# Expert stage of a decoder trunk: fp32 sub-blocks of 32 rows in four column strips, in place of split-precision blocks of 128

## The chip, the cores and the metric

One core of a Trainium2 chip runs the whole program. The metric is the device time in microseconds (us) of one execution; the kernel before was run three times. The profile is of one further execution. TensorE (PE in the profile) multiplies, VectorE is DVE, ScalarE is ACT, GpSimd is POOL, SyncE is SP.

## What is computed

Two layers. Each has a mixing half (a recurrent group and an attention group behind one input projection, merged by one output projection and normalised) and an expert half. The change touches the expert half alone. For 512 tokens of width 1024 a router chooses one group of four experts and in it the best two of four; there are 16 experts. From the reference, cut:

```
def moe_ffn(x2, router_w, router_bias, w_exp_gate, w_exp_up, w_exp_down):
    ...
    expert_idx, gates = route(x2, router_w, router_bias)
    ...
    def expert_block(args):
        xb, e = args
        hb = jax.nn.silu(xb @ w_exp_gate[e]) * (xb @ w_exp_up[e])
        return hb @ w_exp_down[e]
    ...
    return jax.ops.segment_sum(y_sorted * g_sorted[:, None], tok, num_segments=n_tok)
```

Gate and up are 1024 x 512 for each expert, down is 512 x 1024, all in fp32: 6 MB of weights for each expert, 96 MB for each layer. A token's result is the sum of its two experts' rows, weighted with the router's gates; then `x <- LayerNorm(alpha * x + f)`.

## The kernel before, in words

All of it is written out by hand: five engines, each with its own program, tied by semaphores. `due(name, n)` is the wait for the n-th signal of that name in this layer.

**Mixing half.** Weights come as chunks of 512 KB into a ring of four (`raw_a`). ScalarE rounds each to a 32-bit reduced form (`hi_a`, L696), VectorE subtracts to get the rest (`lo_a`, L991), and TensorE multiplies hi by hi, hi by lo and lo by hi (`mm3`, L380 to L382), three fast passes in place of one full fp32 multiplication. Small fp32 multiplications (scores, L481 and L482) are done directly.

**Routing.** VectorE counts for each token its place within its experts (`pre`), the number of 128-row blocks of each expert (`nb`), and the destination row (`idx`). The rows of the first block don't wait for the trip through memory: VectorE builds a selection matrix (`choose`, L1263) and TensorE multiplies it with `x` (L626). All other rows are scattered by POOL into the scratch buffer `xbuf` (eight indirect DMAs, L1428), which SP has filled with constants in the first layer. TensorE runs idle transposes in between (`filler`, L551).

**Expert stage.** Two nested loops on every engine: over the 16 experts, and over the blocks of the expert (a number read from `nblk`). In one turn TensorE multiplies gate and up for the block (48 matmuls of 512 columns through `mm3`), turns the next block's rows (eight transposes, L604), does the down projection of the block before (24 matmuls), and turns the product `hb` (four transposes, L648). ScalarE: rounding of the ring's twelve chunks (L886), the Silu (L914), rounding of rows (L890, L892) and of `ht` (L927), output evacuation (L899, L900). VectorE: the subtraction for each of twelve chunks (L1286), the product (L1332), the lower parts of rows. The ring holds one expert in raw, hi and lo form. SP reloads a pair of chunks (1024 KB) when both have been split (`land`, L328): order of SP's work is order of its program. POOL fetches the next block's rows (L1455) and stores the results (L1452), cut to 32, 64, 96 or 128 rows by the filled count; before the first fetch it waits for the whole scatter. The first load of expert 1's weights waits for the scatter too, and is issued in the same moment as the fetch of the second block's rows (L1432).

**After it.** When all stores have landed, POOL gathers both rows of each token (L1490), VectorE adds them to `x` (L1364), and the second LayerNorm follows.

## Time and profile before

| | us |
|---|---|
| median of three runs | 1258.54 |
| lowest, highest | 1257.52, 1261.98 |
| the profiled execution | 1260.19 |
| its span, first to last instruction | 1258.6 |
| mean granted TensorE clock | 0.949 |

The span is cut on the page into 40 slices of 31.5 us; slices 10 to 19 and 30 to 38 are the expert stages of the two layers. A group of instructions is given with its line in the kernel, its engine, what it writes and reads, its shape and count, total busy time and the mean duration of one. A matmul's duration includes the way through the array; the distance from one to the next is shorter. In the chain of waits, a piece's second number is the time it adds to the chain. An fp32 matmul appears as two records. A granted clock of 1.00 is 2.4 GHz, 0.50 is 1.2 GHz.

### The profile page before, as it was taken

Reading aid. Unit: us, or ns where it says so; the run is one execution under the profiler, and the core shown is the slowest. Engines: PE = TensorE matmul, PEld = TensorE weight load, DVE = VectorE, ACT = ScalarE, POOL = GpSimd, SP = SyncE. Lnnn points to the kernel's source line nnn. Section 1 sums busy time; section 2 is a strip of 40 time slices with the busy share of each in tenths; the row PEclk is TensorE's granted clock in tenths of the full one; section 3 lists DMA queues with packets and bytes.
Section 4 is the critical chain, followed back from the end, with each engine's and each line's share of the span. In section 5 each row is a group of like instructions: output and inputs, shape, how many; then the busy total and the mean of one; then the engine's idle time right before and its main releaser. Section 6 shows DMA issues by size and latency. Waiting matters only on the chain.

```text
span 1258.6 us, 17713 instructions
## 1 busy us (share of the span) xinstructions
PE 1114.3 (89%) x5264; PEld 902.4 (72%) x5265; DVE 936.4 (74%) x1204; ACT 808.8 (64%) x1053; POOL 148.3 (12%) x142
## 2 busy tenths in 40 slices
PE   7999989996999999997189999899979999999940
PEld 6877666885788888886068776668857888888830
DVE  5358475688899999995753674847888999999736
ACT  4334754363899999994232356543639999999721
POOL 0200010002000000000712000110210000000026
PEclk9999999997999999999579999999989999999985
DMA  9942111138999999976412220211599999999643
GB/s 361 357 140 76 46 64 70 67 148 347 357 395 384 406 394 390 392 292 223 182 54 98 76 76 34 67 67 68 205 358 371 401 394 396 398 408 398 254 129 131
DMA packets 55191, 298.14 MB, mean 237 GB/s; under 512 B 6896, under 2 KB 7152, under 8 KB 30064
## 3 DMA queue, kind: packets, MB, share of 16 engines
q1 hardware_dynamic: 44208, 259.36, 53.8%
q0 software_dynamic: 10944, 38.28, 8.5%
q8 instruction: 22, 0.36, 0.1%
q14 instruction: 17, 0.14, 0.0%
HBM read 263.54 MB, written 34.08 MB: 236 GB/s over the span
## 4 chain that ended last, share of the span: by engine, by line
PE 76%; DVE 10%; DMA 4%; ACT 4%; issue 3%; POOL 3%; POOLq 0%; ACTq 0%; SPq 0%; DVEq 0%
PE bank L380 22%; PE bank L382 21%; PE bank L381 21%; PE bank L604 2%; DVE x L1364 2%; POOL xbuf L1428 2%; PE bank L490 1%; DMA raw_a<-we_in 1%; DMA xg<-xbuf 1%; PE bank L566 1%; PE bank L648 1%; DMA yg<-xbuf,small 1%; PE bank L482 1%; PE bank L481 1%; DVE xc L1113 1%
## 5 line engine op out<-in xcount | busy, mean ns | idle before, releaser
L1286 DVE TENSOR_TENSOR lo_b<-raw_b,hi_b 128x1024 fp32r<-128x1024 f32 x240 | 280.3, 1217 | 30.6 <-ACT hi_b L886 30.2
L886 ACT ACTIVATE hi_b<-raw_b 128x1024 fp32r<-128x1024 f32 x240 | 237.6, 1055 | 2.7 <-PE bank L382 2.7
L1286 DVE TENSOR_TENSOR lo_a<-raw_a,hi_a 128x1024 fp32r<-128x1024 f32 x120 | 138.9, 1219 | 8.3 <-ACT hi_a L886 8.1
L696 ACT ACTIVATE hi_a<-raw_a 128x1024 fp32r<-128x1024 f32 (+1 forms) x62 | 61.6, 999 | 112.6 <-PE bank L382 112.6
L886 ACT ACTIVATE hi_a<-raw_a 128x1024 fp32r<-128x1024 f32 x120 | 117.2, 1048 | 0.3
L380 PE MATMUL bank<-hi_a,xb_hi 128*128 128x512 f32 x256 | 105.4, 412 | 9.2 <-DVE xb_lo L1292 4.9
L380 PE MATMUL bank<-xt_hi,hi_a 128*128 128x512 f32 x272 | 108.7, 400 | 3.8 <-DVE xt_lo L976 3.8
L382 PE MATMUL bank<-xt_hi,lo_a 128*128 128x512 f32 x272 | 107.1, 394 | 0.0
L381 PE MATMUL bank<-xt_lo,hi_a 128*128 128x512 f32 x272 | 107.0, 394 | 0.0
L380 PE MATMUL bank<-hi_b,ht_hi 128*128 128x512 f32 x256 | 102.7, 401 | 1.7 <-ACT yb L900 1.7
L382 PE MATMUL bank<-hi_a,xb_lo 128*128 128x512 f32 x256 | 102.0, 398 | 0.0
L381 PE MATMUL bank<-lo_a,xb_hi 128*128 128x512 f32 x256 | 101.7, 397 | 0.0
L382 PE MATMUL bank<-hi_b,ht_lo 128*128 128x512 f32 x256 | 100.1, 391 | 0.0
L381 PE MATMUL bank<-lo_b,ht_hi 128*128 128x512 f32 x256 | 99.7, 389 | 0.0
L382 PE MATMUL bank<-hi_b,xb_lo 128*128 128x512 f32 x256 | 99.7, 389 | 0.0
L380 PE MATMUL bank<-hi_b,xb_hi 128*128 128x512 f32 x256 | 99.6, 389 | 0.0
L381 PE MATMUL bank<-lo_b,xb_hi 128*128 128x512 f32 x256 | 99.6, 389 | 0.0
L991 DVE TENSOR_TENSOR lo_a<-raw_a,hi_a 128x1024 fp32r<-128x1024 f32 (+1 forms) x62 | 71.3, 1152 | 18.2 <-ACT hi_a L696 18.2
L380 PEld LDWEIGHTS bank<-hi_a,xb_hi 128*128 128x128 f32 x256 | 49.5, 194 | 20.2 <-DVE xb_lo L1292 5.7
L380 PEld LDWEIGHTS bank<-xt_hi,hi_a 128*128 128x128 f32 x272 | 52.0, 191 | 15.7 <-DVE lo_a L969 2.9
L380 PE MATMUL bank<-hi_a,n_hi 128*128 128x512 f32 x144 | 60.3, 419 | 1.7 <-ACT v L740 1.7
L381 PEld LDWEIGHTS bank<-xt_lo,hi_a 128*128 128x128 f32 x272 | 52.0, 191 | 11.1 <-issue 0.5
(254 smaller groups left out, 2318.9 us busy)
## 6 DMA issues: line engine op xcount, KB each, us to landing
raw_b<-we_in SPq DMA_DIRECT2D x128, 1024.0 KB, 7.8
raw_a<-we_in SPq DMA_DIRECT2D x64, 1024.0 KB, 8.0
raw_a<-wm_in SPq DMA_DIRECT2D x54, 512.0 KB, 4.3
xbuf<-cst SPq DMA_DIRECT2D x25, 512.0 KB, 7.3
xbuf<-yb POOLq DMA_DIRECT2D x17, 384.0 KB, 7.0
raw_a<-wm_in SPq DMA_DIRECT2D x16, 384.0 KB, 3.0
xg<-xbuf POOLq DMA_DIRECT2D x16, 384.0 KB, 8.3
lnbc<-ln_in SPq DMA_DIRECT2D x4, 1024.0 KB, 7.7
```

The costliest lines, as they stand in the source:

```text
L380: nc.tensor.matmul(o, wh, mh, start=first, stop=False)
L381: nc.tensor.matmul(o, wh, ml, start=False, stop=False)
L382: return nc.tensor.matmul(o, wl, mh, start=False, stop=last)
L481: nc.tensor.matmul(o[:, 0:w], q[:, h, i * P:w], kn[:, h, 0:w], start=True, stop=False)
L482: nc.tensor.matmul(o[:, 0:w], q[:, HEADS + h, i * P:w], kr[:, 0:w], start=False, stop=False)
L604: m = nc.tensor.transpose(bank[2 + half][:, c % 4 * P:(c % 4 + 1) * P], xg[:, c * P:(c + 1) * P], ident)
L696: nc.scalar.activation(hi(n % RA)[:, 0:w], raw(n % RA)[:, 0:w], ACT.Copy).then_inc(S["a_hi"], 1)
L886: nc.scalar.activation(hi(j), raw(j), ACT.Copy).then_inc(w_hi[j], 1)
L991: nc.vector.tensor_tensor(lo(n % RA)[:, 0:w], raw(n % RA)[:, 0:w], f(hi(n % RA)[:, 0:w]), ALU.subtract).then_inc(S["a_lo"], 1)
L1286: nc.vector.tensor_tensor(lo(j), raw(j), f(hi(j)), ALU.subtract).then_inc(w_lo[j], 1)
L1364: link(nc.vector.scalar_tensor_tensor(out=x[:, i, :], in0=yg[:, 2 * i + k, :], scalar=gate[:, k * TT + i:k * TT + i + 1], in1=x[:, i, :], ...
L1428: pool.indirect_dma_start(out=xrows, out_offset=bass.IndirectOffsetOnAxis(ap=idx[:, c:c + 1], axis=0), in_=x[:, i, :], in_offset=None).the ...
```

## The change

- The expert weights are used as fp32, without hi and lo parts. The 144 KB of ring space hold three experts (`ring`, `chunk`); every expert's pairs have semaphores of their own (`landed`).
- Blocks have 32 rows (`SUB`). `nb` is the rounded-up number of them, at least one. The scratch buffer is 13 fills of 128 rows instead of 25.
- TensorE takes the 32 rows as the stationary side, 32 columns wide, and the weights as the moving side, 256 columns (`WIDE`) at a time. Four such matmuls write the partition groups 0, 32, 64 and 96 of one bank, that is, four column strips of the array: for gate and up two strips each, for down the four quarters of the output.
- Rows travel folded: 32 rows of 1024 become 128 partitions of 256, in pieces of 1 KB. Two sub-blocks (0 and 1) come by selection matrices; the third is fetched by SP, later ones by ScalarE, one at a time, into four slots (`fetch`); results leave through four slots too (`store`). POOL copies a slot to `xs`, from which TensorE turns it.
- TensorE signals a freed buffer with a small transpose (`freed`), twice for each expert.
- The loop over the experts is written out; the loop over an expert's sub-blocks is a real one.
- SP loads expert 0 and the down half of expert 1 during attention, expert 1's gate and up after the output projection, and holds expert 2 until the scatter has landed. Later experts wait for the release of the third one before them.
- The idle transposes ahead of the last down projection go (`filler(7, 16)`); POOL clears the unused half of `hb` ahead of the scatter.

The diff, cut to its core (`...` where lines are left out):

```
-MAX_BLOCKS = N_EXP - 1 + SEQ * 2 // P
+SUB = 32
+LANES = P // SUB
+WIDE = D // LANES
+DEEP = 3
+MAX_SUBS = N_EXP - 1 + SEQ * 2 // SUB
+ROUNDER = float(2 ** 23)
+FILLS = (MAX_SUBS + 3 + LANES - 1) // LANES
+GATE_UP = (0, 2, 1, 3)
...
+        ring = at(34, "ring", [P, DEEP * RING, CH])
...
+        xg = at(179, "xg", [P, 4, WIDE])
+        xt = at(183, "xt", [P, 2, LANES, SUB])
+        ht = at(184, "ht", [P, 2, 2, SUB])
+        sg = at(185, "sg", [P, WIDE])
+        hb = at(186, "hb", [P, WIDE])
+        yb = at(187, "yb", [P, 4, WIDE])
+        choose = at(191, "choose", [P, 2, TT, SUB])
+        xs = at(192, "xs", [P, WIDE])
...
-                        if ly == 0 and n < RA + (MAX_BLOCKS + 3) // 2:
-                            for b in range(2 * (n - RA), min(2 * (n - RA) + 2, MAX_BLOCKS + 2)):
-                                sp.dma_start(xbuf[b], cst[:, 0:D]).then_inc(filled, 16)
+                        if ly == 0 and n < RA + (FILLS + 1) // 2:
+                            for b in range(2 * (n - RA), min(2 * (n - RA) + 2, FILLS)):
+                                sp.dma_start(xrows[b * P:(b + 1) * P, :], cst[:, 0:D]).then_inc(filled, 16)
...
+                    def load(e, pairs):
+
+                        for t in pairs:
+                            first = (DEEP - 1 - e % DEEP) * RING + 2 * t
+                            sp.dma_start(ring[:, first:first + 2, :], a["we"][ly, e, t].rearrange("p (c n) -> p c n", c=2)).then_inc(pair_in[e % DEEP][t], 16)
+
+                    sp.wait_ge(*due("pv", HEADS))
+                    sp.wait_ge(*due("nrm_l", QT + KT + LT))
+                    load(0, GATE_UP)
+                    load(0, (4, 5))
+                    sp.wait_ge(*due("nrm_l", sum(SQ_GROUPS)))
+                    load(1, (4, 5))
                     sp.wait_ge(*due("a_lo", N_CHUNK))
...
                     sp.wait_ge(*due("opd", 2 + TT))
-                    for t in range(RA // 2, PAIRS):
...
+                    load(1, GATE_UP)
                     sp.wait_ge(scat, 16 * 2 * TT * (ly + 1))
-                    for t in range(PAIRS):
...
+                    sp.dma_start(xg[:, 2:3, :], lanes(xbuf[2:3])).then_inc(S["first_in"], 16)
+                    load(2, GATE_UP)
+                    load(2, (4, 5))
+                    for e in range(DEEP, N_EXP):
+                        sp.wait_ge(*due("gu_free", e - DEEP + 1))
+                        load(e, GATE_UP)
+                        sp.wait_ge(*due("dn_free", e - DEEP + 1))
+                        load(e, (4, 5))
                     if ly < DEPTH - 1:
+                        sp.wait_ge(*due("gu_free", N_EXP - 1))
                         for n in range(RA):
-                            sp.wait_ge(w_lo[n], N_EXP * (ly + 1) + 1)
                             sp.dma_start(raw(n), a["wm"][ly + 1, n]).then_inc(pre_in[n], 16)
                     sp.wait_ge(*due("lnb", TT))
                     sp.dma_start(lnbc[:, :, :], a["ln"][ly, 1].partition_broadcast(P)).then_inc(S["ln2_in"], 16)
@@ -365,12 +361,11 @@
...
+                    def pick_rows(which):
+
+                        for i in range(TT):
+                            for j in range(LANES):
+                                m = nc.tensor.matmul(bank[3][j * SUB:(j + 1) * SUB, 0:WIDE], choose[:, which, i, :], x[:, i, j * WIDE:(j + 1) * WIDE], start=(i == 0), stop=(i == TT - 1))
+                        m.then_inc(S["xrd"], 1)
+
+                    def turn_x(rows):
+                        for c in range(2):
+                            m = nc.tensor.transpose(bank[2][:, c * P:(c + 1) * P], rows[:, c * P:(c + 1) * P], ident)
+                        m.then_inc(S["xbt"], 1)
+
+                    def turn_next():
+                        pe.wait_ge(S["xcp"], gc)
+                        turn_x(xs)
+                        pe.reg_add(gc, gc, 1)
+
+                    def freed(name):
+                        nc.tensor.transpose(bank[7][0:SUB, 0:SUB], ident[0:SUB, 0:SUB], ident[0:SUB, 0:SUB]).then_inc(S[name], 1)
+
+                    def gate_up(e):
+
+                        for k in range(DT):
+                            if k % 4 == 0:
+                                pe.wait_ge(*landed(ly, e, k // 4))
+                                pe.wait_ge(*landed(ly, e, 2 + k // 4))
+                            for j in range(LANES):
+                                c0 = k % 2 * F_EXP + j % 2 * WIDE
+                                m = nc.tensor.matmul(bank[0][j * SUB:(j + 1) * SUB, 0:WIDE], xt[:, k % 2, k // 2, :], chunk(e, 4 * (1 - j // 2) + k // 2)[:, c0:c0 + WIDE], start=(k == 0), stop=(k == DT - 1))
+                        m.then_inc(S["gud"], 1)
...
+                    def down(e):
 
                         pe.wait_ge(S["yevd"], gd)
-                        pe.wait_ge(S["htl"], gd)
...
+                        pe.wait_ge(S["hth"], gd)
+                        for t in range(FT):
+                            if t % 2 == 0:
+                                pe.wait_ge(*landed(ly, e, 4 + t // 2))
+                            for j in range(LANES):
+                                m = nc.tensor.matmul(bank[5][j * SUB:(j + 1) * SUB, 0:WIDE], ht[:, t % 2, t // 2, :], chunk(e, 8 + t)[:, j * WIDE:(j + 1) * WIDE], start=(t == 0), stop=(t == FT - 1))
+                        m.then_inc(S["yd"], 1)
                         pe.reg_add(gd, gd, 1)
...
+                    pick_rows(0)
+                    pe.wait_ge(*due("xgd", 1))
+                    turn_x(xg[:, 0, :])
                     pe.wait_ge(*due("nbd", 1))
-                    with pe.Fori(0, N_EXP) as e:
-                        blocks = pe.value_load(nblk[0:1, bass.ds(e, 1)], min_val=1, max_val=TT)
-                        with pe.Fori(0, blocks):
+                    pe.wait_ge(*due("hbz", 1))
+                    for e in range(N_EXP):
+                        blocks = pe.value_load(nblk[0:1, e:e + 1], min_val=1, max_val=SEQ // SUB)
+                        with pe.Fori(0, blocks) as b:
                             pe.wait_ge(S["xbl"], gx)
...
+                            if e:
+                                with pe.If(b < 1):
+                                    freed("gu_free")
+                            gate_up(e)
+                            if e == 0:
+                                with pe.If(b < 1):
+                                    pe.wait_ge(*due("chosen1", 1))
+                                    pick_rows(1)
+                                    pe.wait_ge(*due("xgd", 2))
+                                    turn_x(xg[:, 1, :])
+                                with pe.If(b > 0):
+                                    turn_next()
+                            else:
+                                turn_next()
+                            if e:
+                                with pe.If(b < 1):
+                                    down(e - 1)
+                                    freed("dn_free")
+                            with pe.If(b > 0):
+                                down(e)
                             pe.wait_ge(S["hbd"], g)
-                            for c in range(FT):
+                            for c in range(2):
                                 m = nc.tensor.transpose(bank[4][:, c * P:(c + 1) * P], hb[:, c * P:(c + 1) * P], ident)
                             m.then_inc(S["htt"], 1)
                             pe.reg_add(g, g, 1)
                             pe.reg_add(gx, gx, 1)
...
+                    freed("gu_free")
+                    down(N_EXP - 1)
+                    freed("dn_free")
...
-                    filler(7, 16)
-                    down()
...
+                    def fetch():
+
+                        act.wait_ge(xg_in, x_goal)
+                        act.dma_start(xg[:, bass.ds(act.snap(xslot, min_val=0, max_val=3), 1), :], lanes(xbuf[bass.ds(act.snap(xrow, min_val=0, max_val=MAX_SUBS + 2), 1)])).then_inc(xg_in, 16)
...
+                    def store():
+
+                        act.wait_ge(S["yevd"], gy)
+                        act.wait_ge(yst, y_goal)
+                        act.dma_start(lanes(xbuf[bass.ds(act.snap(yrow, min_val=0, max_val=MAX_SUBS - 1), 1)]), yb[:, bass.ds(act.snap(yslot, min_val=0, max_val=3), 1), :]).then_inc(yst, 16)
...
+                    act.wait_ge(*due("xrd", 1))
+                    nc.scalar.activation(xg[:, 0, :], bank[3][:, 0:WIDE], ACT.Copy).then_inc(S["xgd"], 1)
+                    act.reg_add(gt, g, ly)
+                    act.wait_ge(S["xbt"], gt)
+                    nc.scalar.activation(xt[:, :, :, :], bank[2][:, 0:WIDE].rearrange("p (k j r) -> p k j r", k=2, r=SUB), ACT.Copy).then_inc(S["xbl"], 1)
                     act.wait_ge(*due("nbd", 1))
-                    with act.Fori(0, N_EXP) as e:
...
+                    for e in range(N_EXP):
+                        blocks = act.value_load(nblk[0:1, e:e + 1], min_val=1, max_val=SEQ // SUB)
                         with act.Fori(0, blocks) as b:
...
+                            act.wait_ge(S["gud"], g)
+                            nc.scalar.activation(sg[0:2 * SUB, :], bank[0][2 * SUB:P, 0:WIDE], ACT.Silu).then_inc(S["sgs"], 1)
+                            if e == 0:
+                                act.wait_ge(scat, 16 * 2 * TT * (ly + 1))
+                            fetch()
+                            if e == 0:
+                                with act.If(b > 0):
+                                    store()
+                            else:
+                                store()
+                            act.reg_add(g, g, 1)
+                    store()
+                    act.wait_ge(xg_in, x_goal)
+                    act.wait_ge(yst, y_goal)
+                    nc.scalar.activation(lbias[0:N_EXP, :], lbias[0:N_EXP, :], ACT.Copy).then_inc(S["allst"], 1)
...
-                    link(nc.vector.tensor_scalar(nb, cnt, float(P), 1.0, ALU.is_gt, ALU.add))
-                    for k in range(2, TT):
-                        link(nc.vector.scalar_tensor_tensor(out=nb, in0=cnt, scalar=float(k * P), in1=nb, op0=ALU.is_gt, op1=ALU.add))
+                    link(nc.vector.tensor_scalar(nb, cnt, SUB / 2 - 0.5, 1.0 / SUB, ALU.add, ALU.mult))
+                    link(nc.vector.tensor_scalar(nb, nb, ROUNDER, None, ALU.add))
+                    link(nc.vector.tensor_scalar(nb, nb, -ROUNDER, 1.0, ALU.add, ALU.max))
...
+                    for i in range(TT):
+                        m = nc.vector.tensor_scalar(choose[:, 1, i, :], iota[:, SUB:2 * SUB], dstk[:, i:i + 1], None, ALU.is_equal)
+                    link(m)
+                    for i in range(TT):
+                        m = nc.vector.scalar_tensor_tensor(out=choose[:, 1, i, :], in0=iota[:, SUB:2 * SUB], scalar=dstk[:, TT + i:TT + i + 1], in1=choose[:, 1, i, :], op0=ALU.is_equal, op1=ALU.add)
+                    m.then_inc(S["chosen1"], 1)
...
+                    def take_y():
+
+                        dve.wait_ge(S["yd"], gy)
+                        dve.wait_ge(yst, y_goal)
+                        nc.vector.tensor_copy(yb[:, bass.ds(dve.snap(yslot, min_val=0, max_val=3), 1), :].rearrange("p o n -> p (o n)"), bank[5][:, 0:WIDE]).then_inc(S["yevd"], 1)
+                        dve.reg_add(gy, gy, 1)
+                        dve.reg_add(y_goal, y_goal, 16)
```

## Rows read from the trace of the kernel before

**Rows 1.** The page: busy us (share) xinstructions, then DMA share by slice.
```profile
PE 1114.3 (89%) x5264; PEld 902.4 (72%) x5265; DVE 936.4 (74%) x1204; ACT 808.8 (64%) x1053; POOL 148.3 (12%) x142
...
DMA  9942111138999999976412220211599999999643
```

**Rows 2.** Stretches: length, busy PE, PEld, DVE, ACT, POOL, then PEclk, DMA share, GB/s.
```profile
304.00:310.00 6.00, 3.72 (x14) 3.25 (x15) 3.65 (x4) 4.44 (x6) 0.55 (x1) 0.50 1.01 423
310.00:316.00 6.00, 6.00 (x18) 4.62 (x17) 6.00 (x7) 4.80 (x6) 0.00 (x0) 0.60 1.01 348
345.00:400.00 55.00, 55.00 (x265) 45.80 (x264) 50.68 (x50) 53.41 (x63) 3.13 (x6) 1.00 1.01 394
```

**Rows 3.** The chain that ended last: start us, length us, what.
```profile
275.72 1.11 DVE choose L1263 x4
...
295.64 8.47 DMA xg<-xbuf
...
504.43 0.87 PE bank L604 x8
...
522.17 0.87 PE bank L604 x8
...
593.28 3.25 DMA xbuf<-yb
...
899.95 1.11 DVE choose L1263 x4
...
1214.28 2.83 DMA xbuf<-yb
```

**Rows 4.** The same chain at the stage's two ends, in narrower stretches.
```profile
587.11 0.23 PE bank L380
...
597.46 1.32 POOL yg L1490
...
1218.02 1.01 POOL yg L1490
```

**Rows 5.** Groups by form: xcount, busy us, mean ns, idle before.
```profile
L1286 DVE TENSOR_TENSOR lo_b<-raw_b,hi_b 128x1024 fp32r<-128x1024 f32 x240 | 280.3, 1217 | 30.6 <-ACT hi_b L886 30.2
L886 ACT ACTIVATE hi_b<-raw_b 128x1024 fp32r<-128x1024 f32 x240 | 237.6, 1055 | 2.7 <-PE bank L382 2.7
...
L1332 DVE TENSOR_TENSOR hb<-bank,sg 128x512 f32<-128x512 f32 x32 | 21.9, 684 | 12.0 <-PE bank L382 12.0
...
L1408 POOL TENSOR_TENSOR acc<-sq 128x512 f32<-128x512 f32 x8 | 12.8, 1597 | 304.3 <-ACT sq L707 304.3
...
L481 PE MATMUL bank<-kn,q 128*128 128x512 f32 x16 | 8.2, 593 | 0.0
...
L481 PE MATMUL bank<-kn,q 128*128 128x256 f32 x16 | 4.8, 383 | 0.0
```

**Rows 6.** DMA issues of the whole span: xcount, KB each, us to landing.
```profile
xbuf<-yb POOLq DMA_DIRECT2D x17, 384.0 KB, 7.0
...
xg<-xbuf POOLq DMA_DIRECT2D x16, 384.0 KB, 8.3
...
xbuf<-yb POOLq DMA_DIRECT2D x14, 256.0 KB, 6.2
xg<-xbuf POOLq DMA_DIRECT2D x12, 256.0 KB, 7.3
...
xg<-xbuf POOLq DMA_DIRECT2D x4, 128.0 KB, 2.4
...
xbuf<-yb POOLq DMA_DIRECT2D x1, 128.0 KB, 5.3
```

**Rows 7.** Timeline, weight loads of line 587: four together, then the first alone.
```profile
268.89 0.32 PEld L587 LDWEIGHTS bank<-cst,scores_t 16*128 16x128 f32 x4 [0.17 <-ACT scores_t L862]
...
268.89 0.14 PEld L587 LDWEIGHTS bank<-cst,scores_t 16*128 16x128 f32 x1 [0.17 <-ACT scores_t L862]
```

**Rows 8.** Timeline of SP, expert weights around the scatter.
```profile
295.37 0.81 SPq L328 DMA_DIRECT2D raw_a<-we_in  x2
```

More of the change, by code:

```diff
@@ L297, in _ @@
                 sp.dma_start(rb[:, :], a["rb"][:, :]).then_inc(init, 16)
-                one, two = sp.alloc_register("sp_one"), sp.alloc_register("sp_two")
                 sp.wait_ge(cst_in, 16)
@@ L623, in _ @@
                     pe.wait_ge(*due("chosen", 1))
-                    for c in range(DT):
-                        for i in range(TT):
-                            m = nc.tensor.matmul(bank[2 + c // 4][:, c % 4 * P:(c % 4 + 1) * P], x[:, i, c * P:(c + 1) * P], choose[:, i, :], start=(i == 0), stop=(i == TT - 1))
-                        if c % 4 == 3:
-                            m.then_inc((S["xbt"], S["hbt"])[c // 4], 1)
+                    pick_rows(0)
+                    pe.wait_ge(*due("xgd", 1))
@@ L868, in _ @@
                     transposed_out(1)
-                    upper_0(range(0, 1))
                     normalise(0, 3)
@@ L1295, in _ @@
-                    lower_0(range(0, 2))
-                    lower_x()
-                    lower_0(range(2, 8))
-                    link(nc.vector.tensor_scalar(blk0, iota[:, 0:N_BLK], float(P), None, ALU.mult))
-                    link(tt(cnt, cnt, first[:, 0:N_EXP], ALU.add))
-                    mine, before = by_exp[:, 0], by_exp[:, 1]
-                    ends = cnt.unsqueeze(1).to_broadcast([P, N_BLK, N_EXP])
-                    starts = first[:, 0:N_EXP].unsqueeze(1).to_broadcast([P, N_BLK, N_EXP])
@@ new lines, in _ @@
+                    pool.reg_mov(slot, 2)
+                    for e in range(N_EXP):
+                        blocks = pool.value_load(nblk[0:1, e:e + 1], min_val=1, max_val=SEQ // SUB)
+                        with pool.Fori(0, blocks) as b:
+                            if e == 0:
+                                with pool.If(b > 0):
+                                    take_rows()
+                            else:
+                                take_rows()
+                    pool.reg_add(gt, gt, 2)
```

343 lines of the change are left out of this document (83 added, 260 removed).

## The prediction

> **What bounds the kernel now.** I read the page of the profile first: TensorE is busy 89% of the span, VectorE 74%, ScalarE 64% [rows 1]. Then the stretches: from 345 to 400 us TensorE is busy all the time at the full clock (1.00, the level of 2.4 GHz), and the DMA engines have a busy share of 1.01 at 394 GB/s [rows 2]. So in the expert stage two limits stand on each other. The chain of waits says which one ends last: every 17.73 us the same eight transposes of line 604 return (504.43, 522.17), and between them only matmuls of lines 380 to 382, 0.23 us apart [rows 3, 4]. One period is one expert, whose block never holds more than 128 rows: 72 x 0.2275 + 12 x 0.109 = 17.7 us. TensorE sets the pace. The DMA side needs nearly the same: 6.29 MB of weights and, from the sizes of the row transfers, 0.66 MB of rows for each expert; 6.95 MB at 394 GB/s are 17.6 us.
>
> What the change touches runs from the four selection operations (L1263, at 275.72 and 899.95) to the issue of the first gather (L1490, at 597.46 and 1218.02): 321.7 and 318.1 us [rows 3, 4], 639.8 of the 1258.6 us span. The rest of both layers keeps its operations. I take it as unchanged: expert 0's loads start earlier in a stretch of attention where DMA is mostly idle (the low digits of the page's DMA line [rows 1]), and their completion is not what the old stage waited for first.
>
> **What it removes.** The splits of the weights: on ScalarE 240 copies of 1.05 us and on VectorE 240 subtractions of 1.22 us for two thirds of the ring, and half as many for the rest [rows 5]. None is on the steady path, so by itself this gives nothing; it matters because the ring can then hold three experts instead of one. It also removes the padding. The stores were cut to multiples of 32 rows (384 KB = 3 x 32 rows), so their sizes count the new sub-blocks: 17 x 3 + 14 x 2 + 1 = 80 [rows 6], 40 in each layer.
>
> **What a sub-block costs TensorE.** Gate and up are 8 x 4, down 4 x 4 fp32 matmuls of 256 columns with 32-column weights. An fp32 matmul is two records. Their durations are 593 ns for 512 columns and 383 for 256: 210 ns for 256 columns of streaming, 170 fixed [rows 5]. So a sub-block is 48 matmuls, 96 passes of 0.21 us. What the old trace doesn't show is two matmuls in different column strips at once. The bounds: no overlap, 96 x 0.21 = 20.2 us; four at once, 24 x 0.21 = 5.0 us. Issue doesn't stand in the way of four: four pairs of load and matmul of line 587 go out in 0.32 us, the last load lasting 0.14, so one pair takes about 0.06 us [rows 7], just above the 0.053 that four strips want. (At 0.06 flat, 96 pairs would be 5.8 us.) I take four at once, at 0.227 us each, the distance at which the present series runs (0.23 in rows, 17.73 us over its period), not 0.21: 24 x 0.227 = 5.45 us.
>
> To that come four transposes at 0.109 us = 0.44 (the eight of line 604 take 0.87 in the chain), and four changes between strips and the whole array. A change that lets the array run empty costs at least the fixed 0.17 us and a weight load that isn't hidden; 0.25 each, 1.0 together (bounds 0, as the old switches between transposes and matmuls show next to none, and 4 x 0.4). The loop's own turn 0.2. **7.1 us per sub-block**, bounds 5.5 and 8.0 with four strips at work. The Trainium skill, TensorEngine Tiling (Array Packing), section Key Properties, says that changing the tiling mode, not just the tile, drains TensorE; no row here shows such a change, and without that rule the pace would be 6.1 us and the stage DMA-bound.
>
> The other engines fit under 7.1 us: VectorE four copies or products of 256 columns (the 512-column product takes 0.68), ScalarE one Silu of 256 columns and two DMA issues, POOL one copy of 256 columns (a 512-column addition takes 1.6) [rows 5]. The 12 of 25 fills of the scratch buffer that go ran beside the first layer's projection, behind TensorE: nothing. POOL's new clearing of `hb` ahead of the scatter is under 0.5 us and is not charged. The small transposes that report a freed buffer: 30 in a layer at 0.13 = 4 us.
>
> **The start.** After 275.72: selection 0.8, 16 gathering matmuls in strips 2.0, two evacuations and two transposes with their latencies 2.0: gate and up of sub-block 0 begin after 4.8 us, at 280.5 (before: 285.94). The second gather adds 2.6. Then a new wait: gate and up of sub-block 1 end near 292, but the rows of sub-block 2 come through the scattered buffer. The scatter has landed at 295.37, when SP issued the next expert's loads [rows 8]; the 128 KB fetch, now issued ahead of the held weights, lands some 3.2 us later (2.4 is the median of the 128 KB fetches, 5.3 the one store under load) [rows 6], POOL copies 0.8: 299.4. Wait: 7.6 us. In the old kernel a wait of 8 us for the same cause (8.47 us for 512 KB behind the weights [rows 3]) left the clock at 0.50 and 0.60 for some 6 us [rows 2]; I charge 3.
>
> **Weights.** Experts 0 and 1 are resident; the third is held until 295.37. Its gate and up half lands after 4.2 MB, some 10.5 us, at 306. It is wanted at 314 or later. From there 17.6 us an expert against 2.5 x 7.1 = 17.8: hidden, barely. If the pace were faster, weights would be what is late next.
>
> **The end.** The last down projection is in the forty; after it evacuation 0.6, one store 2.8 to 3.25 [rows 3], a ScalarE copy and the issue of the gather 1.2: 5.1 us.
>
> **Sum.** T = 4.8 + 40 x 7.1 + 2.6 + 7.6 + 3 + 4 + 5.1 = 311.1 us. Against 321.7 and 318.1: 10.6 + 7.0 = 17.6 us less. The profiled execution took 1260.19 us (span 1258.6 and 1.6 around it) and gives 1242.6; it lies 1.65 above the median of 1258.54, so **1241 us**. Every 0.1 us of pace is 8 us of time; the break-even is 7.1 + 17.6/80 = 7.32 us.
>
> **Rivals.**
> 1. *DMA sets the pace* (6.3 us per sub-block or less). For: the share of 1.01. T = 19.65 (275.72 to 295.37) + 14 x 17.6 + 11 for what is left of the last expert + 5.1 = 282; twice that is 75 less: 1183. At the 423 GB/s of a stretch with weights alone [rows 2] DMA would need 266 and TensorE at 6.1 needs 271; the larger decides: 1160.
> 2. *The row fetches set the pace*, the case on the slow side. ScalarE issues a fetch only when the one before has landed, and its Silu stands behind that wait in program order. Transfers under load landed in 7.3 us (256 KB), 8.3 (384 KB) and 5.3 (128 KB) [rows 6]; the new ones have 128 packets of 1 KB, more than the 64 to 96 of the old ones, and share their queue with the stores. For it: more packets landed later. Against: the one 128 KB transfer under load. It decides above 7.32 us. At 7.9 us: T = 316 + 27.1 = 343, +46: 1305; at 8.3, 1337.
> 3. *Two strips at once.* The two passes of one fp32 matmul use the same strip and must follow each other. If matmuls start strictly in order, the next strip's first pass can start only with the second pass of this one, so never more than two run: 48 x 0.227 = 10.9, pace 12.5 us, T = 527: 1673. The Trainium skill, TensorE: Matmul & The Clock Gate, section Part 3, says that matmuls start and end in strict program order; the trace agrees as far as it goes, its matmuls standing in order 0.23 us apart [rows 4]. Against it: that the passes are queued per strip isn't excluded by any row.
> 4. *No overlap at all* (the change doesn't do what it says), or the half clock throughout: 20.2 + 1.6 = 22 us, T about 907: 2430.
>
> **Chances.** Forecast 0.44 (pace 6.6 to 7.7, own range 1201 to 1289; of it 0.27 faster, 0.10 same, 0.07 slower), DMA 0.16 (faster), fetches 0.22 (0.21 slower, 0.01 same), two strips 0.13, no overlap 0.05. Faster by over 0.5% (what a measurement of this kernel can tell from no change) 0.43, within it 0.11, slower 0.46. The likeliest single case is on the fast side, though the slow ones weigh more together. The range takes the first three, 0.82: from 1160 to 1337.
>
> **What would show it.** Right: matmul starts of neighbouring strips overlapping, some 96 in 5.5 us; from one Silu to the next 7.1 us; one idle stretch of TensorE near 292 to 299 for the fetched rows; DMA share just under 1 in the stage; expert waits near nothing. Wrong: Silu spacing of 8 with ScalarE waiting on the fetch (rival 2), TensorE waiting for weights (rival 1), passes never more than two deep (rival 3), each pass 0.21 us after the last (rival 4), or a granted clock of 0.5 in mid-stage. A gap at each change of form much longer than 0.25 us would upset the pace without any rival.

## The result, and the profile after

The changed kernel takes **1443.28 us** (median of 4 runs, 1439.02 to 1449.54) against 1259.62 (4 runs, 1257.52 to 1261.98): a ratio of 1.146, 95% interval [1.141, 1.151]. The forecast was 1241, its range 1160 to 1337. The profiled execution took 1439.02 us, its span is 1437.2.

The page after: busy time by engine, the DMA line in fortieths of the span, then the DMA queues with packets and MB.

```profile
PE 1101.9 (77%) x10612; PEld 711.5 (50%) x10612; DVE 518.0 (36%) x1007; ACT 299.9 (21%) x503; POOL 139.8 (10%) x154
...
DMA  9422025587866857753413211255976667577614
...
q1 hardware_dynamic: 42744, 253.33, 45.6%
q10 hardware_dynamic: 21120, 20.97, 4.4%
```

VectorE and ScalarE are relieved as the change intends (74% and 64% before [rows 1]), but TensorE fell from 89% to 77% of a longer span and the DMA digits from 9 to 5 to 8. Nothing is the bound by throughput any more, so something is the bound by waiting. The stretches (length, busy time by engine, granted clock, DMA share, GB/s), and the share of the chain that ended last, say what:

```profile
345.00:400.00 55.00, 35.94 (x442) 17.97 (x438) 5.30 (x16) 1.79 (x5) 1.66 (x5) 0.81 0.74 291
```

```profile
DMA xbuf<-yb 26%; DMA xg<-xbuf 13%; PE bank L625 8%; PE bank L375 6%; PE bank L377 6%; PE bank L376 6%; PE bank L636 3%; DVE x L1333 2%; PE bank L485 1%; DMA yg<-xbuf,small 1%; PE bank L673 1%; POOL xbuf L1393 1%; PE bank L476 1%; PE bank L
```

Where before TensorE was busy 55.0 of 55 us at 394 GB/s [rows 2], it is busy 35.9 now, at 291 GB/s, and 39% of the chain is two transfers of 128 KB: the store of results (`xbuf<-yb`) and the fetch of scattered rows (`xg<-xbuf`). The chain itself (start us, length us, what), early in the stage and at its end:

```profile
292.54 11.30 DMA xg<-xbuf
...
305.17 22.64 DMA xbuf<-yb
...
330.10 12.57 DMA xg<-xbuf
```

```profile
676.37 3.86 DMA xbuf<-yb
680.49 3.33 DMA xbuf<-yb
684.69 0.99 POOL yg L1424
```

A fetch alone takes 11.3 to 12.6 us while weights flow; a store that stands in its queue behind a fetch issued just ahead of it takes twice that, 22.64. Many others lie between, at 15 to 19 us. At the stage's end, when the weights are in, the same stores take 3.3 to 3.9. Before, transfers of 256 and 384 KB under full load landed in 6.2 to 8.3 us [rows 6]. Who stands behind them is in the waits of ScalarE (us in total, times, longest):

```profile
ACT sg L921 <- DMA xbuf<-yb: 352.4, 27, 24.3
ACT sg L921 <- PE bank L625: 283.3, 45, 8.6
...
ACT sg L921 <- DMA xg<-xbuf: 84.6, 5, 21.9
```

`ACT sg L921` is the Silu. It needs only the gate sums of TensorE (L625), but in ScalarE's program it stands behind the fetch and the store of the step before, each of which waits until its predecessor has landed (L889, L899).

The stage, measured as the prediction measured it, from the four selections to the issue of the first gather, runs from 273.29 to 684.69 and from 988.32 to 1399.44: 411.4 and 411.1 us, where 311.1 was forecast (before 321.7 and 318.1 [rows 3, 4]). The missing 100 us a layer over 40 sub-blocks are 2.5 us each: the mean step takes about 9.6 us, not 7.1. It is a mean of two kinds of step: in the timeline after, Silu starts lie 5.57 and 6.33 us apart (399.74, 405.31, 411.64) where no landing is late, and 7 to 25 us where one is.

TensorE's own part, which carried most of the forecast's doubt, is seen in the same timeline:

```profile
401.59 3.66 PE L625 MATMUL bank<-ring,xt 128*32 128x256 f32 x64 [0.46 <-issue]
...
405.18 0.20 PEld L606 LDWEIGHTS bank<-cst,xs 128*128 128x128 f32 x2 [0.41 <-issue]
405.18 0.44 PE L606 MATMUL bank<-cst,xs 128*128 128x128 f32 x2
405.31 0.38 ACT L921 ACTIVATE sg<-bank 64x256 f32<-64x256 f32 x1 [5.19 <-PE bank L625]
...
405.55 1.93 PE L636 MATMUL bank<-ring,ht 128*32 128x256 f32 x32
...
452.08 6.34 PE L625 MATMUL bank<-ring,xt 128*32 128x256 f32 x64 [0.17 <-issue]
```

64 passes of 256 columns in 3.66 us are 57 ns each: four strips at once, where one pass alone streams for 0.21 us [rows 5]. The last line is a price of a long wait: the same 64 passes take 6.34 us after an idle stretch, where the granted clock is 0.50, the lower level:

```profile
452.00:457.00 5.00, 4.92 (x48) 2.76 (x52) 0.23 (x1) 0.00 (x0) 0.00 (x0) 0.50 0.18 56
```

### The profile page after: what moved, and what is told of

The parts are those of the page before. It is cut to its first block, busy times and chain, and to the rows that moved or that the text cites. A ratio compares the mean times of both kernels' runs of the same rounds, so it can differ in the third digit from the quotient of the medians.

```text
span 1437.2 us, 27133 instructions
## 1 busy us (share of the span) xinstructions
PE 1101.9 (77%) x10612; PEld 711.5 (50%) x10612; DVE 518.0 (36%) x1007; ACT 299.9 (21%) x503; POOL 139.8 (10%) x154
## 3 DMA queue, kind: packets, MB, share of 16 engines
q10 hardware_dynamic: 21120, 20.97, 4.4%
## 4 chain that ended last, share of the span: by engine, by line
DMA 41%; PE 36%; issue 10%; DVE 8%; ACT 2%; POOL 1%; ACTq 1%; POOLq 0%; DVEq 0%; SPq 0%
DMA xbuf<-yb 26%; DMA xg<-xbuf 13%; PE bank L625 8%; PE bank L375 6%; PE bank L377 6%; PE bank L376 6%; PE bank L636 3%; DVE x L1333 2%; PE bank L485 1%; DMA yg<-xbuf,small 1%; PE bank L673 1%; POOL xbuf L1393 1%; PE bank L476 1%; PE bank L477 1%; DMA xbuf<-x,small 1%
## 5 line engine op out<-in xcount | busy, mean ns | idle before, releaser
L625 PE MATMUL bank<-ring,xt 128*32 128x256 f32 x5120 | 337.2, 422 | 5.8 <-issue 4.1
L1303 DVE TENSOR_TENSOR hb<-bank,sg 64x256 f32<-64x256 f32 x80 | 33.3, 417 | 616.8 <-ACT sg L921 616.8
L625 PEld LDWEIGHTS bank<-ring,xt 128*32 128x32 f32 x5120 | 181.3, 121 | 136.4 <-issue 56.5
L921 ACT ACTIVATE sg<-bank 64x256 f32<-64x256 f32 x80 | 30.4, 380 | 720.4 <-DMA xbuf<-yb 352.4
L636 PE MATMUL bank<-ring,ht 128*32 128x256 f32 x2560 | 171.6, 414 | 1.2 <-DVE yb L1290 0.8
L673 PE MATMUL bank<-cst,hb 128*128 128x128 f32 x160 | 40.6, 342 | 129.0 <-DVE hb L1303 128.8
L636 PEld LDWEIGHTS bank<-ring,ht 128*32 128x32 f32 x2560 | 80.6, 117 | 65.9 <-issue 29.6
L606 PE MATMUL bank<-cst,xs 128*128 128x128 f32 x156 | 36.4, 318 | 73.5 <-POOL xs L1401 73.5
L606 PEld LDWEIGHTS bank<-cst,xs 128*128 128x128 f32 x156 | 16.4, 147 | 106.4 <-POOL xs L1401 79.7
L377 PEld LDWEIGHTS bank<-xt_hi,lo_a 128*128 128x128 f32 x272 | 51.4, 189 | 10.8
L377 PE MATMUL bank<-hi_a,n_lo 128*128 128x512 f32 x144 | 56.7, 394 | 0.0
L376 PE MATMUL bank<-lo_a,n_hi 128*128 128x512 f32 x144 | 56.6, 393 | 0.0
```

Source lines behind the costliest of these rows:

```text
L376: nc.tensor.matmul(o, wh, ml, start=False, stop=False)
L377: return nc.tensor.matmul(o, wl, mh, start=False, stop=last)
L606: m = nc.tensor.transpose(bank[2][:, c * P:(c + 1) * P], rows[:, c * P:(c + 1) * P], ident)
L625: m = nc.tensor.matmul(bank[0][j * SUB:(j + 1) * SUB, 0:WIDE], xt[:, k % 2, k // 2, :], chunk(e, 4 * (1 - j // 2) + k // 2)[:, c0:c0 + WID ...
L636: m = nc.tensor.matmul(bank[5][j * SUB:(j + 1) * SUB, 0:WIDE], ht[:, t % 2, t // 2, :], chunk(e, 8 + t)[:, j * WIDE:(j + 1) * WIDE], start ...
L673: m = nc.tensor.transpose(bank[4][:, c * P:(c + 1) * P], hb[:, c * P:(c + 1) * P], ident)
```

## The experiments

The trace suggests that row transfers set the pace (the mechanism of rival 2), for one of two reasons. Theory A: their pieces take turns with the pieces of the weights. Theory B: each transfer has a long fixed time, and only one is in flight. Against both stands theory C, that TensorE's strips or its clock hold the step, and the reading that the weights come too late because of the hold. A "piece" is one contiguous run of bytes of a transfer, a packet of the profile: 1 KB for rows, 8 KB for weights.

**1. Row transfers left out.** The fetch and store in the loop only post their semaphores, so no rows are fetched and no results stored; from the fourth on, every sub-block computes on stale rows. (Here, in the half-row kernel and in the wide fetch below, one more copy ahead of the loop fills the slot that would hold nothing.)

```diff
-  act.dma_start(xg[...], lanes(xbuf[...])).then_inc(xg_in, 16)
+  act.sem_inc(xg_in, 16)
-  act.dma_start(lanes(xbuf[...]), yb[...]).then_inc(yst, 16)
+  act.sem_inc(yst, 16)
```

> Leaves out every row fetch and every row store inside the expert loop; the semaphores are counted up by ScalarE at once, the rest runs as it is. Theory A (the changed kernel waits for its row transfers: the rows' queue gets about one 1 KB packet for every four 8 KB weight packets while weights flow) and theory B (each transfer has a long fixed time to landing, and one in flight at a time is what costs): both expect the stage to fall to the pace of TensorE or of the weights, 6 to 7 us per sub-block, about 1170 to 1220 us. Theory C (TensorE itself is slow: changes between strips and whole array, or the half clock): stays above 1350 us.

Measured: 1155.48 us (one execution; its stale rows route to 79 sub-blocks, not 80, which is worth some 6 us). C falls, and so does the lateness of weights, since the hold is still there; A and B both expected this. Stretch and timeline of that kernel:

```profile
345.00:400.00 55.00, 54.95 (x886) 30.11 (x889) 12.38 (x36) 3.17 (x9) 3.61 (x9) 1.00 1.01 421
```

```profile
401.51 0.38 ACT L922 ACTIVATE sg<-bank 64x256 f32<-64x256 f32 x1 [5.94 <-PE bank L625]
...
407.84 0.38 ACT L922 ACTIVATE sg<-bank 64x256 f32<-64x256 f32 x1 [5.94 <-PE bank L625]
```

A step takes 6.33 us; TensorE is busy all the time and the DMA engines move weights alone at 421 GB/s. That rate gives the two prices used below: 421 / 16 = 26.3 GB/s for one DMA engine, so a weight piece of 8 KB holds it 0.31 us. A row piece of 1 KB holds it 0.05 us (4.4% of 16 engines' 1437.2 us, over the 21120 packets of queue q10).

**2. Half the pieces; smaller weight pieces.** First, only strips 0 and 1 of each fetch and store are moved (half of every row is stale or missing). Then, rows whole again, each weight load is cut into two or four, with pieces of 4 or 2 KB.

```diff
-  act.dma_start(xg[...], lanes(xbuf[...]))
+  act.dma_start(xg[0:P // 2, ...], lanes(xbuf[...])[0:2])      # store alike
```

```diff
-  sp.dma_start(ring[:, first:first + 2, :], a["we"][ly, e, t]...)
+  for h in range(parts):        # 2: 4 KB pieces, 4: 2 KB pieces
+      sp.dma_start(<part h of ring>, <part h of we>)
```

> Moves only the first 64 of the 128 pieces of each row fetch and store (the other half of the rows is left out). Theory A: 8 instead of 16 packets per DMA engine and sub-block on the rows' queue, so about half of the loss goes: 1270 to 1330 us. Theory B: the landing time is fixed, stays within 2% of 1443 us.

> Same kernel, each 1 MB load of weights issued as two loads of 4 KB per partition instead of one of 8 KB. Theory A (turns are counted in packets): the rows' packets come round twice as often, 1270 to 1340 us. Theory B: no change, 1430 to 1455 us. A third reading, that the share goes by bytes: no change either.

> The same in four loads of 2 KB per partition. Theory A: row transfers four times as fast as in the changed kernel while weights flow; the stage is then bound by TensorE or by the weights, which lose some 5 to 8% to smaller packets: 1190 to 1260 us. Theory B: 1430 us or more. SP issues 24 loads for each expert at 0.33 us, 8 us of some 17, which should hide.

Measured: 1440.35 us (one execution, with 82 sub-blocks) for half the pieces; ratio to before 1.135 [1.130, 1.140] with 4 KB (1427.51, median of three executions; a fourth took 5838.95 us, for which there is no explanation, and is in neither figure), 1.091 [1.085, 1.097] with 2 KB (1369.07), where the changed kernel has 1.146. Half the pieces came out as B said; the smaller weight pieces gained, which B excludes, but far less than A said (1270 to 1340, 1190 to 1260). So the size of a weight piece counts, the number of row pieces hardly does, and neither theory holds as it stood. Starts of 1 KB row packets, counted in the trace in steps of 2 us while weights flow:

```
changed kernel   24 25 25 25 25 24 24      weights 8 KB
half the pieces  13 12 13 14 11 11 11      weights 8 KB
4 KB weights     about 41                  2 KB weights about 60
```

**3. Throttle, width, hold.** SP lets only two, or one, of the weight loads be in flight from the third expert on; in another kernel the fetch takes the same 128 KB as 32 pieces of 4 KB into a spare tile (rows stay stale); in the last, the hold is undone and the third expert's loads go out before the scattered rows have landed.

```diff
+  if len(sent) >= n and e >= 2: sp.wait_ge(*sent[-n])     # n = 2, n = 1
```

```diff
-  act.dma_start(xg[...], lanes(xbuf[...]))
+  act.dma_start(xw[0:SUB, :], xbuf[...].rearrange("b p d -> (b p) d"))
```

```diff
   load(1, GATE_UP)
+  load(2, GATE_UP)
+  load(2, (4, 5))
   sp.wait_ge(scat, ...)
   sp.dma_start(xg[:, 2:3, :], ...)
-  load(2, GATE_UP)
-  load(2, (4, 5))
```

> SP issues a 1 MB weight load (from the third expert on) only when the load before the previous one has landed: two in flight at most, where the changed kernel has up to six. Theory A1 (a row packet waits for one packet of each weight load in flight on its DMA engine, so the 4 to 1 seen comes from about four loads in flight): row transfers land about twice as fast, 1200 to 1330 us. Theory A2 (the ratio of four weight packets to one is fixed between the two queues, whatever is in flight): no gain, 1420 us or more.

> The same with one weight load in flight. Theory A1: one packet to one, row transfers four times as fast; the weights then lose the time between one landing and the next issue, some 2 us on 2.6 us, so 4.6 x 6 = 27 us an expert may become the bound: 1300 to 1450 us, with no wait of ScalarE for row transfers left. Theory A2: slower than 1450 us, with those waits still there.

> The row fetch brings the same 128 KB as 32 pieces of 4 KB into a spare tile (its rows are not used, the output is left to stale slots); stores stay in 128 pieces of 1 KB. If the pieces of one transfer are spread over all 16 DMA engines, each gets 2 packets instead of 8 and the fetch's part of the wait goes: 1300 to 1360 us. If always eight pieces go to one engine (as the unchanged time with half the rows suggests), four engines get 8 each and nothing is gained: 1420 to 1460 us.

> Undoes the hold: the third expert's weights are loaded right after expert 1's gate and up, ahead of the scatter's landing. The scatter then shares the DMA engines with them and lands some 3 to 6 us later, but 6 MB of weights are out of the way. Theory A (row transfers are slow only while weights flow): as many weight bytes flow beside fewer row transfers, so it gains up to 14 us a layer: 1415 to 1445 us. If the hold was worth what it costs to write it: 1450 us or more.

Measured: two in flight 1402.76, ratio 1.115 [1.109, 1.121]; one in flight 1624.92 (one execution; slow as A2 said, but without the waits for rows, as A1 said: the weights are late now, ScalarE's Silu waits 874 us for TensorE's gate sums and 16 for stores); wide fetch 1412.37 (one execution); no hold 1433.38, ratio 1.136 [1.130, 1.141]. The hold costs about 1%, at the edge of what the two intervals separate, not the 14.6% that are lost. The first three fit none of the theories by size. The page's queue lines have the key, packets over transfers: each transfer ends with one mark of 4 bytes on every DMA engine that it used.

```profile
q10 hardware_dynamic: 10824, 10.75, 2.3%
...
xg<-xbuf ACTq DMA_DIRECT2D x82, 64.0 KB
xbuf<-yb ACTq DMA_DIRECT2D x82, 64.0 KB
```

```profile
q10 hardware_dynamic: 14400, 20.98, 4.7%
...
xw<-xbuf ACTq DMA_DIRECT2D x80, 128.0 KB, 3.2
xbuf<-yb ACTq DMA_DIRECT2D x80, 128.0 KB
```

The changed kernel has 21120 packets for 160 transfers: 132 each, 128 pieces and **4** marks. With half the pieces (first block; stale rows route to 82 sub-blocks) it is 10824 / 164 = 66: 64 pieces and 2 marks. With the wide fetch (second block) 14400 = 80 x 132 + 80 x 48: a fetch of 32 pieces has 16 marks. So `lanes()`, which puts the 4 strips in front of the 32 rows, lets a transfer use 4 DMA engines with 32 pieces each; half of it uses 2, again with 32 each, which is why halving changed so little. The wide fetch leaves the store its 32, and there a store still lands in 15 to 16 us. And each row piece waits for one weight piece of its engine: 0.31 + 0.05 = 0.36 us a turn gives 8 / 0.36 = 22 row packets in 2 us on four engines (24 to 25 counted), 0.205 us with 4 KB pieces 39 (41).

A landing is more than its turns. Of the 3.33 us of the store that ends the first layer's stage, 32 pieces of 0.05 us are 1.6, so 1.7 us lie before the first and behind the last of them. With the counted turns (0.325 us, or 0.195 with 4 KB) this gives, as an estimate: a fetch, 32 turns, 12.1 us (11.3 to 12.6 in the chain); fetch and store together on the same four engines, 64 turns, 22.5 (22.64); with 4 KB weights 14.2 (11.5 to 12.6 in that kernel's chain). The last is too high, and the 12.1 us would be too low for the stores beside the wide fetch: the count is good to some 20%.

Why the time moved so little is hinted at by the spacing of the steps. With 4 KB weights those of over 10 us, from one Silu to the next, shrank from 15.1 to 12.5 us in the mean, but there are 38 of them instead of 30 (of 78). A long step lets a whole expert's weights through and leaves the next steps undisturbed; a shorter one leaves weights for the next. The spacing fits this; no run tests it.

By the Trainium skill, DMA: Bandwidth & Descriptors, section Why a DMA increments its semaphore by 16 and not by 1, a transfer uses the largest number of engines up to 16 that divides the slowest dimension of both sides, and from ScalarE or SyncE these are the lowest-numbered ones; the marks in these traces agree, 4, 2 and 16; which engines they are, the traces don't name. The Trainium skill's same page, section Queues, rings and completion order, lets an engine alternate between queues by packets of several pieces; here the rates fit one piece against one piece, and the measurement decides.

**4. Spread the rows.** If that is the cause, the same pieces and bytes with 32 rows as the outermost dimension should use 16 engines with 8 each.

```diff
-  act.dma_start(xg[:, slot, :], lanes(xbuf[row])).then_inc(xg_in, 16)
-  act.reg_add(x_goal, x_goal, 16)
+  for j in range(LANES):
+      act.dma_start(xg[j * SUB:(j + 1) * SUB, slot, :],
+                    xbuf[row].rearrange("b r d -> r b d")[:, :, j * WIDE:(j + 1) * WIDE]).then_inc(xg_in, 16)
+  act.reg_add(x_goal, x_goal, 64)                             # store alike
```

With it go the same for the fetch alone, the same without the hold, and a control: two transfers of two strips each, which is more transfers in flight without the spread.

> Every row transfer is issued as four, one for each strip of 32 partitions, so that its outermost dimension is 32 rows and not 4 strips; the pieces and bytes are the same. Engine-count theory (each transfer of the changed kernel leaves only 4 end marks of 4 bytes in the trace where the weight loads leave 16, so its 128 pieces lie on 4 DMA engines, 32 to each, and each piece waits for one weight packet: 0.31 + 0.05 us, 32 times = 11.5 us): with 8 pieces to an engine a landing is 3 to 5 us, the waits on xg and xbuf are gone, 1150 to 1200 us. Rival, in-flight theory (a transfer's fixed cost and its being one in flight set the pace whatever the spread): 1400 to 1450 us. Rival, issue theory (eight issues a step on ScalarE instead of two take the place of the wait): 1250 to 1350 us.

> Only the fetch is issued as four, the store stays as it was. Engine-count theory: the store's 32 pieces on each of 4 engines are left, alone in their queue for most of the time, at 11.5 us against a step of 6.25 us while weights flow: 1300 to 1400 us. In-flight theory: 1400 to 1450 us, and no change of the row packets' rate.

> Each row transfer is issued as two, of two strips each: more transfers and in flight together, but the outermost dimension is 2. Engine-count theory, if a transfer always takes the engines from the first on: 2 engines with 64 pieces each, 23 us under load, 1650 to 2000 us; if the two take different engines: as the changed kernel, 1420 to 1460 us. In-flight theory (two of each in flight together help): 1250 to 1400 us.

> Both row transfers issued as four, and the third expert's weights not held until the scattered rows have landed. Engine-count theory: the DMA engines are then the bound of the stage (left out altogether, the row transfers gave 1155 us), so bytes that start earlier end earlier: 2 to 15 us under the same kernel with the hold. Rival: the first fetch and the scatter are late behind the weights, and the hold costs nothing or gains: within 3 us of it or above it.

Measured: spread 1317.64, ratio 1.045 [1.042, 1.048]; fetch alone 1420.84, 1.128 [1.124, 1.133]; two by two 1599.64 (one execution); spread without hold 1302.98, 1.034 [1.030, 1.037]. Queue line and issues of the spread kernel, then of the control, then the chains of both:

```profile
q10 hardware_dynamic: 30720, 21.01, 5.5%
...
xg<-xbuf ACTq DMA_DIRECT2D x320, 32.0 KB, 5.5
xbuf<-yb ACTq DMA_DIRECT2D x320, 32.0 KB, 5.8
```

```profile
q10 hardware_dynamic: 21120, 20.97, 3.8%
...
xg<-xbuf ACTq DMA_DIRECT2D x160, 64.0 KB
xbuf<-yb ACTq DMA_DIRECT2D x160, 64.0 KB
```

```profile
431.89 7.06 DMA xbuf<-yb
441.01 7.00 DMA xbuf<-yb
450.07 7.26 DMA xbuf<-yb
459.39 6.32 DMA xbuf<-yb
```

```profile
399.56 19.93 DMA xbuf<-yb
...
432.29 19.33 DMA xbuf<-yb
...
458.20 20.41 DMA xbuf<-yb
```

640 transfers of 48 packets have 16 marks each, 320 of 66 have 2. The spread alone takes 126 us off; the control adds 156, and its row packets start at 12 to 13 in 2 us: both transfers of two strips use the same two engines. More transfers in flight without more engines made it slower, so the number of engines is the cause, of the 126 us at least. Three sizes were off:

- The control came out below its 1650 to 2000.
- The spread kernel missed 1150 to 1200 and fell into the range of the issue theory (1250 to 1350). Both have a part. A landing is still 6.3 to 7.3 us (16 turns of 0.325, fetch and store together, and the fixed 1.7 make 6.9), and between one landing and the next issue's last transfer the chain has 2 us of issues (438.95 to 441.01): a step of 9 us, all of it on ScalarE's path, as only one may be in flight.
- The fetch alone gained only 22 us and fell into the range of the in-flight theory (1400 to 1450), though not with its unchanged packet rate: row packets start at up to 60 in 2 us. The waits moved from the store to the fetch (71 and 345 us on the Silu). That the fetch's 8 pieces on the store's four engines stand behind its 32 would explain it; it is argued.

The hold costs 15 us here, as expected.

**5. The rest.** Two transfers of each kind in flight, on one semaphore for even and one for odd sub-blocks; 4 KB weight pieces; both. All start from the spread kernel without the hold.

```diff
-  act.wait_ge(xg_in, x_goal)
-  <four transfers>.then_inc(xg_in, 16)
+  for hf in range(2):
+      with act.If(<parity of the sub-block is hf>):
+          act.wait_ge(xg_in2[hf], x_goals[hf])
+          <four transfers>.then_inc(xg_in2[hf], 16)           # store, VectorE and POOL alike
```

> The spread kernel without the hold (each row transfer as four, 1303 us), and the weight loads in packets of 4 KB instead of 8 KB. Turn theory (a row piece waits for one weight packet of its engine; fetch and store share a queue, 16 pieces to an engine, (0.16 + 0.05) x 16 = 3.4 us instead of 5.7): the step is no longer held by landings for most of the time, 1180 to 1240 us. Rival, fixed-latency theory (some 5 to 6 us of a spread landing are issue, write and mark, whatever the weight packets): 1285 to 1320 us.

> The spread kernel without the hold (1303 us), with two fetches and two stores allowed in flight, on a semaphore for the even and one for the odd sub-blocks; weights in packets of 8 KB as before. Turn theory with one queue for both: 16 pieces of each engine's 5.7 us are queue time a step, under the 6.25 us of a step, so the waits for landings nearly go: 1180 to 1250 us. Rival, queue theory (the row queue is already full, a second transfer in flight only waits longer): 1285 to 1320 us. The added branches should show as under 1 us a step.

> Both: row transfers spread, two in flight, weights in packets of 4 KB, no hold. Bound by the DMA engines' bytes (row transfers left out gave 1155 us; 42 MB of row bytes at 50 ns a KB over 16 engines add some 40 us of engine time to the 480 us of weights, so 1165 to 1215 us). If it is not under 1255 us something other than landings holds the step.

Measured: 4 KB pieces 1257.75, ratio 1.000 [0.998, 1.002]; two in flight 1240.26, 0.986 [0.984, 0.989]; both **1229.20, 0.977 [0.975, 0.980]**, faster than either kernel. A stretch, the chain, the issues and the Silu's largest wait of the last:

```profile
350.00:400.00 50.00, 46.57 (x741) 27.01 (x733) 10.08 (x28) 2.67 (x7) 2.80 (x7) 1.00 1.04 392
```

```profile
431.65 4.87 DMA xg<-xbuf
438.98 4.91 DMA xg<-xbuf
```

```profile
404.90 2.15 ACTq L914 DMA_DIRECT2D xbuf<-yb  x4
...
408.99 2.25 ACTq L899 DMA_DIRECT2D xg<-xbuf  x4
```

```profile
ACT sg L939 <- DMA xg<-xbuf: 427.0, 65, 7.3
```

The granted clock is 1.00 and the DMA share 1.04: in mid-stage the DMA engines are full, at 392 GB/s with the row pieces in it. Yet the profile has TensorE wait for expert weights only once, 1.3 us, so that their bytes are the bound is not shown. Landings are 4.9 us, of which 16 turns of 0.195 are 3.1. The four issues of a fetch or a store hold ScalarE's queue 2.2 us, 4.4 a step. The profile puts a fetch's landing last before 65 of 80 Silus; by the program the newest landing is no longer one that a Silu has to wait for. Whether landings or issues keep the Silu late is open.

Two in flight came out in its range. 4 KB alone is 18 us above its range and both together 14 us above. The sum behind the latter had 42 MB of row bytes and 40 us for them; the queue moves 21 MB (20480 pieces), and at 0.05 us over 16 engines they are 64 us.

The ladder: 1443 changed; 1318 spread; 1303 no hold; 1240 two in flight; 1229 4 KB pieces; 1155 with no rows moved at all. Of those last 74 us the row pieces would be up to 64 by this estimate, if the engines had no idle time to take them in; no run says how much is row bytes and how much issue.

## Why the prediction was wrong

The forecast was the other side of no change. By its own steps:

- **What is removed, 80 sub-blocks:** held. VectorE and ScalarE lost their splits, and there are 80 fetches and 80 stores.
- **TensorE's sub-block, 7.1 us:** right in kind, too high by 0.8. With the rows left out a step is 6.33 us. 96 passes at 57 ns are 5.5, as summed. The two pairs of transposes with the changes of form around them take 0.37 us each (L606 at 405.18, L636 at 405.55), 0.74 together, where 0.44 for transposes and 1.0 for changes were summed. Before, four transposes without such a change take 0.35 us (below), so a change costs some 0.1 us, not 0.25. The 0.2 of the loop doesn't show; the small transpose, charged apart, is 0.13. By the Trainium skill, TensorEngine Tiling (Array Packing), section Key Properties, a change of tiling mode drains TensorE; a drain of the size that the forecast gave it isn't seen here. Rivals 3 and 4 fall too: 64 passes in 3.66 us can't be two at a time at 0.227 us each.
- **"The other engines fit under 7.1 us":** the step that failed. It counted for ScalarE one Silu and two DMA issues, not the two landings that its program puts between them. Under load these took 11 to 23 us, and the mean step is 9.6 us instead of 7.1.
- **The price in rival 2:** the right mechanism, named and weighed at 0.22, at the wrong price. It read landings of 5.3 to 8.3 us off transfers of another queue (POOL's) with rows of 4 KB and set the number of pieces and KB against them. Neither is the measure: it is the pieces on one DMA engine, times the turn that each shares with a weight piece. From `lanes()` that is 32 on four engines instead of 8 on sixteen, some 12 us for one transfer and 22.6 for two. The mean step of 9.6 us lies above the 8.3 at which the range ended.
- **The start:** held. Gate and up of sub-block 0 begin 5.4 us after the selections (4.8 forecast); after sub-block 1 (289.48) POOL has the fetched rows at 296.64, a wait of 7.2 us (7.6).
- **The clock:** 3 us were charged, once, and the rows it came from show 12 us below full level, not 6 (304 to 316 us at 0.50 and 0.60 [rows 2]). It fell again behind long landings: 0.81 from 345 to 400 us against 1.00 [rows 2], and 1.00 again in the last kernel of experiment 5.
- **Weights hidden behind the hold, "barely":** held in that TensorE is not seen waiting for weights in the stage of the changed kernel. But the hold moves weights beside later row transfers, and costs 10 us of 1443 and 15 of 1318.
- **The end:** 4.2 us from the last store to the gather, 5.1 forecast for it with the evacuation.
- **Rival 1, DMA sets the pace, 1160:** its number is near what appears when the row transfers are left out (1155), but by luck: its sum had the row bytes in it, and in that kernel TensorE is busy 54.95 of 55 us beside a DMA share of 1.01.

The sum with the measured stage closes: 100.3 and 100.0 us more than 311.1 make 1242.6 + 200.3 = 1442.9, beside 1439.02 for the profiled execution; outside the stages the changed kernel is some 4 us shorter, which was forecast as nothing.

For the price of a change of form, the four transposes in the kernel before, and the matmul behind them:

```profile
404.24 0.60 PE L648 MATMUL bank<-cst,hb 128*128 128x128 f32 x4
...
404.59 0.48 PE L380 MATMUL bank<-hi_a,xb_hi 128*128 128x512 f32 x1
```

## What to carry to other kernels

Before a transfer is put on an engine's path, read the outermost dimension of both its access patterns: in these runs that was how many DMA engines it got (4, 2, or 16 for 32 rows), and its landing under load was some 1.7 us and the pieces on the fullest of them times the sum of its own piece and the other queue's, to within some 20%. Packets over transfers in the queue lines of the profile show it at once (pieces plus 1, 2, 4 or 16 marks). And where an engine both computes and issues, count the landings that its program waits for between two computations, not the time of its issues; a second semaphore by parity took 63 us off the spread kernel without the hold.

## What the runs showed that was not expected

- Half the bytes on half the engines land hardly sooner: 1440.35 us with 82 sub-blocks against 1443.28 with 80.
- Small pieces beside 8 KB weight pieces move one for one, so 128 KB of 1 KB pieces on four engines wait for 1 MB of weights. Cutting the weight pieces to 4 KB costs the rate little (392 GB/s with the rows in it, against 406 to 412 with 8 KB and two in flight) and takes a counted turn from 0.325 to 0.195 us; with 2 KB pieces 303 GB/s were moved from 345 to 510 us.
- Fp32 matmuls of four column strips overlap fully, two passes each, at 57 ns a pass of 256 columns, and a change between strips and the whole array costs some 0.1 us.
